# Ten of eleven K rounds of a down-projection by one level of Strassen's algorithm, outputs summed in SBUF

## The diff under test

Rounds 0 to 9 are taken in five groups of two rounds. In a group, a pass `p` takes one weight unit of each of its two rounds (two output tiles by eight K tiles) as a 2x2 block matrix of 128x512 blocks, and the activations as a 2x2 block matrix of two rounds by two halves of the tokens, and forms seven products instead of eight, each of four K tiles by 288 columns (12 matmuls). There are 8 passes in a group and 40 in all. Combinations of the weight blocks are made by VectorE; the low parts of three products of a pass are made by VectorE, of the other four by GpSimd; weight parts stand in five slots of half a unit. The seven forms of the activations and their parts are made once for each group, by ScalarE and VectorE, in two sets of buffers. The products of a pass leave PSUM by ScalarE and VectorE into `du` and `y`, and GpSimd adds `du` to `y`, once in a pass of the first group, three times in later ones. Round 10 is done plainly, in 32 tail operations of 12 matmuls, one for each output tile and half of the tokens. The diff, cut to its core:

```diff
+DG = ROUNDS // 2
...
+DP = DG * KD // 2
+D_ORDER = (O_A11, O_S3, O_S2, O_S1, O_A12, O_A22, O_S4)
+D_VEC = (O_A11, O_S3, O_A12)
+D_POOL = (O_S2, O_S1, O_A22, O_S4)
+D_SLOTS = 5
+D_TAIL = OPS * DP
+HU = UNIT // 2
...
+    def d_bank(p, o):
+        return pb[:, 4 * (p % 2) + (0, 1, 2, 3, 0, 2, 1)[o], 0:TH]
+    def d_src(p, o):
+        unit, half = {O_A11: (0, 0), O_S3: (0, 0), O_S2: (0, 0), O_S1: (0, 1),
+                      O_A12: (1, 0), O_S4: (1, 0), O_A22: (1, 1)}[o]
+        return dr[d_raw(p, unit)][:, HU * half:HU * (half + 1)]
...
+            if p % (KD // 2) == (0 if g else 2):
+                if g:
+                    sp.wait_ge(d_used, UP_OPS + d_at(KD // 2 * g - 1, O_S4) + 1)
+                if g < DG - 1:
+                    for block in (1, 3, 0, 2):
+                        form_load(g + 1, block, 2 * g + 2 + block // 2, block % 2)
...
+            sp.wait_ge(d_sum, UP_SUMS + 4 * p + 4)
+            sp.wait_ge(d_lop, UP_OPS + 4 * p + 2)
+            d_load(p + 2, 0)
+            sp.wait_ge(d_lop, UP_OPS + 4 * p + 4)
+            d_load(p + 2, 1)
...
+        def down_hi(p, o):
+            q = d_at(p, o)
+            if o == O_A11:
+                act.wait_ge(d_landed[d_raw(p, 0)], d_landings(p))
+            elif o in (O_A12, O_A22):
+                act.wait_ge(d_landed[d_raw(p, 1)], d_landings(p))
+            else:
+                act.wait_ge(d_sum, UP_SUMS + 4 * p + {O_S3: 1, O_S1: 2, O_S2: 3, O_S4: 4}[o])
+            slot_free(q)
+            sc.activation(dh[q % D_SLOTS][:], d_src(p, o), ACT.Copy).then_inc(d_hi, 1)
...
+        def down_p1(p):
+            act.wait_ge(d_used, UP_OPS + d_at(p, O_A11) + 1)
+            if p < 2:
+                act.wait_ge(u2_done, KF - 1)
+            else:
+                act.wait_ge(du2, KF - 1 + p - 1)
+            sc.activation(p1[p % 2][:], d_bank(p, O_A11), ACT.Copy).then_inc(dp1, 1)
+        def down_copy11(p):
+            act.wait_ge(d_used, UP_OPS + d_at(p, O_A12) + 1)
+            sc.activation(y_part(p, 0, 0), d_bank(p, O_A12), ACT.Copy).then_inc(dy11c, 1)
...
+            down_hi(p, O_S4)
+            if p == 0:
+                conv_tap2(KF - 1, 1)
...
+            if g == 0:
+                down_copy11(p)
+            next_hi(O_S2)
...
+            next_hi(O_S1)
...
+                    form_hi(g + 1, o)
+            if p == DP - 4:
+                act.wait_ge(*form_landed(DG, 0))
+                sc.activation(th[:], tl[:].bitcast(F32), ACT.Copy).then_inc(t_hi, 1)
+            next_hi(O_A12)
...
+        def down_lo(p, o):
+            q = d_at(p, o)
+            pool.wait_ge(d_hi, UP_OPS + q + 1)
+            pl.tensor_tensor(dl[q % D_SLOTS][:], d_src(p, o), dh[q % D_SLOTS][:].bitcast(F32),
+                             ALU.subtract).then_inc(d_lop, 1)
+        def u2_adds(p):
+            pool.wait_ge(du2, KF - 1 + p + 1)
+            if p >= KD // 2:
+                pool.wait_ge(dy21, KF + p - KD // 2 + 1)
+                pl.tensor_tensor(y_part(p, 1, 0), y_part(p, 1, 0), du[:], ALU.add).then_inc(d_pool, 1)
+                pool.wait_ge(dy12, KF + p - KD // 2 + 1)
+                pl.tensor_tensor(y_part(p, 0, 1), y_part(p, 0, 1), du[:], ALU.add).then_inc(d_pool, 1)
+            pool.wait_ge(dy22, KF + 2 * p + 2)
+            pl.tensor_tensor(y_part(p, 1, 1), y_part(p, 1, 1), du[:], ALU.add).then_inc(d_pool, 1)
...
+            if p + 1 < DP:
+                down_lo(p + 1, O_S2)
+                down_lo(p + 1, O_S1)
+        for t in range(2 * KD):
...
+        def form_lo(g, o):
+            dve.wait_ge(df_hi, 16 + OPS * g + D_ORDER.index(o) + 1)
+            dve.wait_ge(df_raw, 8 + 4 * g + 4)
+            v.tensor_tensor(dform[g % 2][o][:, 1], draw[g % 2][o][:], dform[g % 2][o][:, 0].bitcast(F32),
+                            ALU.subtract).then_inc(df_lo, 1)
+        def down_lo(p, o):
+            q = d_at(p, o)
+            dve.wait_ge(d_hi, UP_OPS + q + 1)
+            v.tensor_tensor(dl[q % D_SLOTS][:], d_src(p, o), dh[q % D_SLOTS][:].bitcast(F32),
+                            ALU.subtract).then_inc(d_lov, 1)
+        def down_s3(p):
+            dve.wait_ge(d_lov, 3 * p + 1)
+            v.tensor_tensor(d_src(p, O_S3), d_src(p, O_A11), d_src(p, O_S1), ALU.subtract).then_inc(d_sum, 1)
+        def down_s1(p):
+            dve.wait_ge(d_landed[d_raw(p, 1)], d_landings(p))
+            dve.wait_ge(d_sum, UP_SUMS + 4 * p + 1)
+            v.tensor_tensor(d_src(p, O_S1), d_src(p, O_S1), d_src(p, O_A22), ALU.add).then_inc(d_sum, 1)
+        def down_s2(p):
+            dve.wait_ge(d_lov, 3 * p + 2)
+            v.tensor_tensor(d_src(p, O_S2), d_src(p, O_A22), d_src(p, O_S3), ALU.subtract).then_inc(d_sum, 1)
+        def down_s4(p):
+            dve.wait_ge(d_lov, 3 * p + 3)
+            dve.wait_ge(d_sum, UP_SUMS + 4 * p + 3)
+            v.tensor_tensor(d_src(p, O_S4), d_src(p, O_A12), d_src(p, O_S2), ALU.subtract).then_inc(d_sum, 1)
+        def y22_first(p):
+            dve.wait_ge(d_used, UP_OPS + d_at(p, O_S3) + 1)
+            if p < KD // 2:
+                v.tensor_copy(y_part(p, 1, 1), d_bank(p, O_S3)).then_inc(dy22, 1)
+            else:
+                dve.wait_ge(d_pool, pool_adds(p - KD // 2))
+                v.tensor_tensor(y_part(p, 1, 1), y_part(p, 1, 1), d_bank(p, O_S3), ALU.add).then_inc(dy22, 1)
+        def down_u2(p):
+            dve.wait_ge(d_used, UP_OPS + d_at(p, O_S2) + 1)
+            dve.wait_ge(dp1, KF - 1 + p + 1)
+            if p:
+                dve.wait_ge(d_pool, pool_adds(p - 1))
+                dve.wait_ge(dy21, KF + p)
+                dve.wait_ge(dy12, KF + p)
+            v.tensor_tensor(du[:], p1[p % 2][:], d_bank(p, O_S2), ALU.add).then_inc(du2, 1)
+        def y22_second(p):
+            dve.wait_ge(d_used, UP_OPS + d_at(p, O_S1) + 1)
+            dve.wait_ge(dy22, KF + 2 * p + 1)
+            v.tensor_tensor(y_part(p, 1, 1), y_part(p, 1, 1), d_bank(p, O_S1), ALU.add).then_inc(dy22, 1)
+        def y11(p):
+            if p >= KD // 2:
+                dve.wait_ge(d_used, UP_OPS + d_at(p, O_A12) + 1)
+                if p < KD:
+                    dve.wait_ge(dy11c, KF + p - KD // 2 + 1)
+                v.tensor_tensor(y_part(p, 0, 0), y_part(p, 0, 0), d_bank(p, O_A12), ALU.add).then_inc(dy11, 1)
+        def y21(p):
+            dve.wait_ge(d_used, UP_OPS + d_at(p, O_A22) + 1)
+            if p < KD // 2:
+                dve.wait_ge(du2, KF - 1 + p + 1)
+                v.tensor_tensor(y_part(p, 1, 0), du[:], d_bank(p, O_A22), ALU.add).then_inc(dy21, 1)
+            else:
+                dve.wait_ge(d_pool, pool_adds(p - 1) + 1)
+                v.tensor_tensor(y_part(p, 1, 0), y_part(p, 1, 0), d_bank(p, O_A22), ALU.add).then_inc(dy21, 1)
+        def y12(p):
+            dve.wait_ge(d_used, UP_OPS + d_at(p, O_S4) + 1)
+            if p < KD // 2:
+                v.tensor_tensor(y_part(p, 0, 1), du[:], d_bank(p, O_S4), ALU.add).then_inc(dy12, 1)
+            else:
+                dve.wait_ge(d_pool, pool_adds(p - 1) + 2)
+                v.tensor_tensor(y_part(p, 0, 1), y_part(p, 0, 1), d_bank(p, O_S4), ALU.add).then_inc(dy12, 1)
+        def form_steps(p):
...
+            sums = {3: (O_S3, O_S2, O_S1), 4: (O_A22,)} if g == 0 else {2: (O_S3, O_S2), 3: (O_S1, O_A22)}
+            for o in sums.get(i, ()):
+                form_sum(g + 1, o)
+            for o in {4: (0, 1), 5: (2, 3), 6: (4, 5), 7: (6,)}.get(i, ()):
+                form_lo(g + 1, D_ORDER[o])
...
+        down_lo(0, O_S3)
+        down_s2(0)
+        form_lo(0, O_S2)
+        sum_c12(KF - 1)
+        form_lo(0, O_S1)
+        form_lo(0, O_A12)
+        down_lo(0, O_A12)
+        down_s4(0)
+        form_lo(0, O_A22)
+        form_lo(0, O_S4)
+        for p in range(DP):
+            y22_first(p)
+            down_u2(p)
+            if p + 1 < DP:
+                down_lo(p + 1, O_A11)
+                down_s3(p + 1)
+                down_s1(p + 1)
+            y22_second(p)
+            if p + 1 < DP:
+                down_lo(p + 1, O_S3)
+                down_s2(p + 1)
+            y11(p)
+            y21(p)
+            form_steps(p)
+            y12(p)
+            if p == 0:
+                conv(KF - 1, 1)
+                conv(KF - 1, 0)
+            if p + 1 < DP:
+                down_lo(p + 1, O_A12)
+                down_s4(p + 1)
+            if p == 0:
+                gate(KF - 1)
         def add_squares(half, k):
...
+        def tail_sum(t):
+            half, m = t // KD, t % KD
+            ym = y[:, m, TH * half:TH * (half + 1)]
+            dve.wait_ge(d_used, UP_OPS + D_TAIL + t + 1)
+            dve.wait_ge(d_pool, pool_adds(DP - 1))
+            v.tensor_tensor(ym, ym, pb[:, t % 7, 0:TH], ALU.add).then_inc(e_done, 1)
...
-        def down_op(q, grp, mm, r):
-
-            r0, r1, half = DN_GROUPS[grp]
-            gh_, gl_ = (gbh, gbl) if grp == 1 else (xl, xh)
-            pe.wait_ge(u_lo, UP_OPS + q + 1)
-            for a in range(2):
-                m_ = 2 * mm + a
```

(160 more changed lines are left out.)

250 lines of the change are left out of this document (142 added, 108 removed).

## The program it belongs to

```python
D_MODEL = 2048
D_FF = (11 * D_MODEL) // 4            # 5632
up = rmsnorm(h, lp['g_pre_ffn']) @ lp['w_up']
c, new_hist = causal_dwconv(conv_hist, up, lp['w_conv'], lp['b_conv'])
gate, val = jnp.split(c, 2, axis=-1)
y = (jax.nn.gelu(gate) * val) @ lp['w_down']          # (576 x 5632) @ (5632 x 2048)
return h + rmsnorm(y, lp['g_post_ffn']), ...
```

## Where the time went without the edit

| | us |
|---|---|
| median of 3 runs | 2606.62 |
| lowest, highest run | 2606.17, 2611.88 |
| span of the profiled execution | 2606.3 |
| TensorE matmuls busy | 2534.0 (97%), 20120 instructions |
| VectorE busy | 1462.9 (56%) |
| ScalarE busy | 1015.1 (39%) |
| GpSimd busy | 731.3 (28%) |
| chain that ended last | PE 88%, DVE 5%, issue 3%, DMA 2% |

### One profiled run, no edit

How to read it: one execution, slowest core, us unless ns; L and a number is a source line. 1 busy time by engine, 2 the same in 40 slices (tenths; PEclk the granted TensorE clock), 3 DMA queues, 4 the chain that set the end, 5 groups by cost and what they waited for, 6 DMA issues and landing times.

```text
span 2606.3 us, 50602 instructions
## 1 busy us (share of the span) xinstructions
PE 2534.0 (97%) x20120; PEld 2434.9 (93%) x20120; DVE 1462.9 (56%) x2100; ACT 1015.1 (39%) x1478; POOL 731.3 (28%) x547
## 2 busy tenths in 40 slices
PE   8999999999999999899999999999999999999997
PEld 7999977777779998899999999999999999999997
DVE  5000144554445478988888888888888202131347
ACT  5211134444335455444444444444444222222342
POOL 3433322122216400111111111111111433335774
PEclk9999999999999999999999999999999999999998
DMA  4333599999996563233333333333334342424654
GB/s 169 123 103 124 162 337 357 371 370 367 368 340 237 183 198 110 93 111 104 111 111 111 105 108 103 106 110 108 111 111 147 135 137 86 156 81 132 224 155 153
DMA packets 147370, 445.07 MB, mean 171 GB/s; under 512 B 17216, under 2 KB 39232, under 8 KB 145536
## 3 DMA queue, kind: packets, MB, share of 16 engines
q1 hardware_dynamic: 130608, 413.26, 46.9%
q10 hardware_dynamic: 15024, 24.70, 2.6%
q0 software_dynamic: 1568, 4.72, 0.5%
HBM read 406.05 MB, written 36.33 MB: 170 GB/s over the span
## 4 chain that ended last, share of the span: by engine, by line
PE 88%; DVE 5%; issue 3%; DMA 2%; ACT 1%; POOL 1%; SPq 1%; ACTq 1%; DVEq 0%; POOLq 0%
PE pb L2199 12%; PE pb L2201 12%; PE pb L2200 12%; PE pb L2225 7%; PE pb L2228 7%; PE pb L2227 7%; PE pb L413 5%; PE pb L415 5%; PE pb L414 5%; PE pb L2113 3%; PE pb L2115 3%; PE pb L2114 3%; PE pb L1993 2%; PE pb L1928 1%; DMA ua<-in_wstream 1%
## 5 line engine op out<-in xcount | busy, mean ns | idle before, releaser
L2199 PE MATMUL pb<-reg,uh 128*128 128x288 f32 x2408 | 713.5, 296 | 12.6 <-DVE u L1695 4.6
L2201 PE MATMUL pb<-reg,ul 128*128 128x288 f32 x2408 | 712.3, 296 | 0.0
L2200 PE MATMUL pb<-reg,uh 128*128 128x288 f32 x2408 | 708.5, 294 | 0.0
L1044 ACT ACTIVATE uh<-ua 128x1024 fp32r<-128x1024 f32 x301 | 317.8, 1057 | 436.5 <-PE pb L2201 203.8
L2199 PEld LDWEIGHTS pb<-reg,uh 128*128 128x128 f32 x2408 | 453.1, 188 | 14.4 <-issue 9.5
L2200 PEld LDWEIGHTS pb<-reg,uh 128*128 128x128 f32 x2408 | 455.8, 189 | 0.0
L2201 PEld LDWEIGHTS pb<-reg,ul 128*128 128x128 f32 x2408 | 454.1, 189 | 0.0
L1645 DVE TENSOR_TENSOR ul<-ua,uh 128x1024 fp32r<-128x1024 f32 x301 | 367.2, 1220 | 103.9 <-ACT uh L1044 103.7
L413 PE MATMUL pb<-xh,wh 128*128 128x288 f32 x1280 | 386.9, 302 | 13.5 <-DVE xl L1289 10.2
L414 PE MATMUL pb<-xl,wh 128*128 128x288 f32 x1280 | 379.1, 296 | 0.0
L415 PE MATMUL pb<-xh,wl 128*128 128x288 f32 x1280 | 378.0, 295 | 0.0
(11 more groups left out here) (254 smaller groups left out, 4379.8 us busy)
## 6 DMA issues: line engine op xcount, KB each, us to landing
ua<-in_wstream SPq DMA_DIRECT2D x292, 512.0 KB, 3.7
pg<-in_kpages SPq DMA_DIRECT2D x128, 512.0 KB, 5.9
pg<-in_vpages SPq DMA_DIRECT2D x128, 512.0 KB, 6.3
wraw<-in_wstream SPq DMA_DIRECT2D x82, 512.0 KB, 3.6
wraw<-in_wstream ACTq DMA_DIRECT2D x32, 512.0 KB, 6.6
wmore<-in_wstream SPq DMA_DIRECT2D x30, 512.0 KB, 3.9
g_d<-gv SPq DMA_DIRECT2D x44, 288.0 KB, 2.1
xh<-g_d SPq DMA_DIRECT2D x8, 1152.0 KB, 10.8
```

Source lines behind the costliest of these rows:

```text
L1044: sc.activation(uh[q % SLOTS][:], ua[src][:], ACT.Copy).then_inc(u_hi, 1)
L2199: te.matmul(out, whk, xhk, start=opens and k == 0, stop=False, skip_group_check=again)
L2200: te.matmul(out, whk, xlk, start=False, stop=False, skip_group_check=again)
L2201: m = te.matmul(out, wlk, xhk, start=False, stop=k == HK - 1, skip_group_check=again)
```

## A guess before measuring

The prediction took TensorE as the bound before the change and VectorE plus GpSimd's shared time in the changed passes. Matmuls -63, groups two to four +60, other passes +16, entry and tail +8: net +21, 2627 us, range 2580 to 2675.

## Timing with the edit

Run time went up by 2.1%.

| | before | after |
|---|---|---|
| median, us | 2607.68 (4 runs) | 2663.3 (4 runs) |
| lowest, highest | 2606.17, 2611.88 | 2660.65, 2664.46 |
| span of the profiled execution | 2606.3 | 2662.2 |
| TensorE matmuls | 20120 | 19640 |

The ratio is 1.0214, 95% interval 1.0202 to 1.0227: 55.6 us slower, with 480 matmuls less.

What follows compares the result with a forecast made beforehand.

Steps and rivals of the forecast that it cites:

- Main cause: Down-projection passes: VectorE and GpSimd exclude each other on SBUF; their shared time, 12.9 us a pass, exceeds TensorE's 11.1.
- The saving of 63 us: Down-projection on TensorE: 3744 matmuls instead of 4224, 480 less at 132 ns each, worth 63 us.
- The passes: Down-projection passes: groups two to four cost +60 us over TensorE's pace, the other 16 passes +16.
- Groups two to four: 24 down-projection passes at about 13.6 us each against TensorE's 11.1, +60 us.
- the forecast's own sum of the two engines' work: One pass: GpSimd 4.8 and 2.0 us, VectorE 4.3 and 1.8 us, together 12.9 us.
- a loop that does not exist: In a pass: last product, VectorE's addition, two GpSimd additions, S2's low part; over 3 us against 3.2 us of covering matmuls.
- The other 16 passes: Down-projection passes outside groups two to four: about 1 us each over TensorE's pace, +16 us.
- Form steps: VectorE in the passes: eleven form operations of about 1.3 us per eight passes, 1.8 us a pass.
- entry and tail at 8 us: Down-projection's start and end: seven forms split within one pass, and a denser tail, +8 us together.

## Review

### Why the prediction got the direction and the mechanism right and the size wrong

The change makes ten of eleven K rounds of the down-projection by seven products instead of eight and pays with work on VectorE and GpSimd. It was measured 55.6 us slower (2607.7 to 2663.3); 20 us slower had been forecast. A pass is the seven products of two output tiles, 84 matmuls or 11.1 us of TensorE; form steps are VectorE's operations for the next group's forms of the activations, up to three in some passes.

- **Main cause, as forecast.** VectorE's operations with two SBUF inputs and GpSimd's operations shut each other out, and in the changed passes they take more time together than TensorE. With GpSimd's operations narrowed to 8 columns, the rest of the columns left out and every instruction and wait in place, the kernel took 2572.5 us, 91 us less; one of VectorE's sums of 512 columns fell from a median of 1.66 us to 0.69, and all passes from the third on ran at TensorE's 11.1 us. The Trainium skill, SBUF — State Buffer, section Who interferes with whom, says that a VectorE instruction with two SBUF inputs contends with a GpSimd instruction that reads SBUF, that one with at most one SBUF input outside the 2-port modes does not, and that the loser fully blocks. The trace agrees on all three: 1.66 against 0.69 us for the first, 0.44 us beside GpSimd and 0.45 without it for additions from PSUM, and ends that follow the other engine's end (a VectorE subtraction ends 0.55 us after GpSimd's, though it takes 0.68 alone and had started 0.8 us before that end).
- **Moving work off the less busy engine gained.** With all of the passes' work on VectorE, up to 3.5 us more of its own operations in a pass, the kernel took 2625.9 us, 37 less. 512 columns take 1.27 us on GpSimd and 0.69 on VectorE, 1.8 times, so each operation given to GpSimd kept VectorE out for longer than VectorE would have needed for it. The Trainium skill, GPSIMD Engine Reference, section Performance versus the Vector engine, puts a two-input addition on GpSimd at about twice VectorE's time; the trace roughly agrees.
- **The saving of 63 us was understated by 7.** 480 matmuls at 0.132 us are 63 us; but the kernel before took 565.7 us for its 4224 matmuls, which at 0.132 us are 558.4. Counted from bare matmul time, as the passes' 11.1 us are, the change starts from -71 us.
- **The passes cost 100 us and not 76.** All 40 had been put at 520 us; they took 543.9. Groups two to four, forecast at 13.6 us a pass, took 13.9 on average (11.4 to 12.2 without form steps, 14.9 with two): 8 us of the miss. The 13.6 was lucky in part: the forecast's own sum of the two engines' work gave 12.9, and only a loop that does not exist (below) stood for the rest. By the durations in this trace when nothing is in the way (1.27 us for a low part and 0.80 for an addition on GpSimd, where 1.2 and 0.7 had been taken) the same sum is 13.6. The other 16 passes had been put at about 12.1 us and took 13.1. About 10 us of their 16 lie in the first pass, whose `du` (the sum of two products that is formed behind the third) comes 11.1 us after its first matmul, where three products are 4.8 us of matmuls, and the next `du` 15.9 us later. Form steps were not badly sized on average: with the forms made for two groups only the kernel took 2611.9 us, 51 us less over 24 passes, 2.1 us a pass where 1.8 had been forecast.
- **The failed step: entry and tail at 8 us.** They cost 27 us, and about 37 with the slow first pass, since the forecast had put the splitting of seven forms within one pass into this term. The down-projection begins 10.2 us later, its 32 tail operations take 59.3 us and not 50.8, and the stretch behind them is 8.1 us longer. Together: -71 + 100 + 27 = +56, against -63 + 76 + 8 = +21 in the forecast. The forecast gave this term no working. In the tail the trace shows two causes: the norm and residual of the first half of the tokens now stand beside only 16 operations of 1.6 us of matmuls, while VectorE takes 2.3 us for each of eight by itself; and in six of the eight, two residual additions last 2.0 us beside GpSimd's low part against 0.93 without it, by estimate 6 of the tail's and the end's 17 us. Putting VectorE's sums for the forms later at the entry, or its sum of squares later in the tail, gave 2659.2 and 2659.3 us, which is not clear of the changed kernel's 2663.3. With all of the passes' work on VectorE the first pass was as slow as here (10.7 and 15.7 us in place of 11.1 and 15.9), so its length is hardly GpSimd's doing. No run took the forms out of the entry, or GpSimd out of the tail, so how the 27 us split between work and lock is not shown.
- **A step that was wrong without moving the number.** The forecast named a loop from a pass's last product over GpSimd's two additions to TensorE's third product. It does not exist: the wait in front of those additions counts the tile's sum of the group before. With two of GpSimd's low parts put between these additions, to break that loop, the kernel became 31 us slower (2693.9), because VectorE then waited 84 us in all for the additions. So the order matters too, and not only the sum of the two engines' work.
- **The granted clock is not the main cause.** It was 0.97 over 2200 to 2400 us in the changed kernel, the 2.4 GHz level with some time at 1.2, and 1.00 there before. With all work of the passes on VectorE it was 1.00, and a pass with two form steps still took 13.7 us.

The seven products do pay once the two engines stay out of each other's way. With all of the passes' work on VectorE, in a better order there and at the entry and in the tail, the kernel took 2611.2 us. With two operations a pass given back to GpSimd, each released so that it runs while VectorE reads PSUM or waits, it took 2592.7 us, ratio 0.9951 (0.9937 to 0.9964) to the kernel before.

### What to carry to other kernels

Before a product is traded for elementwise work, add up VectorE's operations with two SBUF inputs and GpSimd's in one column, not two, and hold the sum against TensorE's time for the same piece; "28% busy" on GpSimd is no free time when VectorE is at 90%. Here work for GpSimd paid where it was released just ahead of VectorE operations that read PSUM. Work that is done once for a group costs its full length if the engine in its stretch is already full, so size the entry, the last pieces and the passes that carry it one by one, and read the count in a wait before drawing a loop through it.

### What the runs showed of the hardware that was not expected

- The time lost to the other engine stands in the trace as busy time: VectorE 92% busy in the changed kernel did 208 operations in 200 us, 259 at 80% with GpSimd narrowed. Only least against median of one line shows it (0.691 against 1.663 us).
- It goes both ways and hits short operations as hard: GpSimd's 288-column additions went from 0.80 to 1.24 us.
- With GpSimd's operations narrowed, one of 8 columns took 0.20 us, but 0.58 or 0.68 where it met a VectorE operation with two SBUF inputs.
